# Routed experts: gate and up projected by one 512-wide matmul, their weights loaded in halves of the contraction

### What does this kernel compute?

```python
# every layer, behind the mixer sub-layer (D = 1024, T = 256, 64 experts, top 8, expert width F = 256, DEPTH = 2)
def swiglu(x, w_gate, w_up, w_down):
    return (jax.nn.silu(x @ w_gate) * (x @ w_up)) @ w_down
...
    idx, gates = route(ht, w_router, router_bias)          # 8 experts and gates for each token
...
    # each routed token: gate * swiglu(token, w_gate[e], w_up[e], w_down[e]), added up by token
...
for l in range(DEPTH):
...
    ffn = (swiglu(h, w_sh_gate[l], w_sh_up[l], w_sh_down[l])
           + routed_moe(h, w_router[l], router_bias[l], w_exp_gate[l], w_exp_up[l], w_exp_down[l]))
    x = layer_norm(DEEPNORM_ALPHA * x + g2 * ffn, ln2_g[l], ln2_b[l])
```

### What does the change do?

Gate and up weights of a slot lie side by side, and a new view `gate_up` gives for one contraction tile of 128 rows both as 2 x 256 columns. The two loops of 256-column matmuls become one loop of 512-column matmuls into a single PSUM bank, with half as many matmuls and weight loads. The weights are still loaded in two halves, but a half is now the first or the last four contraction tiles of both gate and up, so that each partition's contiguous run in HBM is 4 KB where it was 8 KB, and a half is released when half of the loop is done. ScalarE now waits for the whole projection before its silu. The down weights are laid out with the contraction in blocks of 128 rows (two runs of 4 KB for each partition, where it was one of 8 KB), and `mid` is transposed by contiguous columns.

```diff
@@ -206,6 +206,10 @@
         def down_w(s):
             return part_w(s, 2 * KT * F, KT * F).rearrange("p (k d) -> p k d", k=FT)
 
+        def gate_up(s):
+
+            return part_w(s, 0, 2 * KT * F).rearrange("p (q k f) -> p q k f", q=2, k=KT)
+
         ada = [ring[:, s * ADA_W:(s + 1) * ADA_W].rearrange("p (g n) -> p g n", g=4) for s in range(ADA_BUFS)]
         c32v = c32[:, :].rearrange("p (k n) -> p k n", k=KT)
 
@@ -341,7 +345,7 @@
         exp_ready probs_ready pT_done PT_ready pv_done pv_ready wout_in mix_done rows1_in rows2_in ln_stats
         ln_std cols_in t_ready h2A_ready h2D_ready first_link gates_ready table_warm back_done lo_ready order_read x1_ready x2_ready win_rest_in h2T_done router_in rbias_in logits_done esc_ready sh_up_done R_ready
         shsil_ready shmid_ready sel_ready sh_gate_done rank_done table_ready rg_ready
-        sh_landed gate_done S_ready gath_done hT_ready gu_done sil_ready mid_ready midT_done midT_ready down_done
+        sh_landed gu_half_done S_ready gath_done hT_ready gu_done sil_ready mid_ready midT_done midT_ready down_done
         ST_done ST_ready y0_ready y1_ready scat_done sh_free out_done ang_ready hi_ready y_free count_ready key_ready place_ready order_done gc_ready rc_ready pro_link
         ident_ready gates_split hi_copied hx_ready G_ready gT_done dve_link waits_passed dist_ready""".split()
         s = {n: sem(n) for n in names}
@@ -413,14 +417,15 @@
 
             def load_gate_up(l, half, slots, experts):
 
-                dst, w = ((gate_w, w_exp_gate), (up_w, w_exp_up))[half]
+                kts = slice(half * KT // 2, (half + 1) * KT // 2)
                 for slot, e in zip(slots, experts):
-                    src = w[ds(l, 1), ds(e, 1)].rearrange("a b (p k) f -> p (a b k) f", k=KT)
-                    sp.dma_start(dst(slot), src).then_inc(gu_landed[half][slot // 2], 16)
+                    for dst, w in ((gate_w, w_exp_gate), (up_w, w_exp_up)):
+                        src = w[ds(l, 1), ds(e, 1)].rearrange("a b (p k) f -> p (a b k) f", k=KT)
+                        sp.dma_start(dst(slot)[:, kts, :], src[:, kts, :]).then_inc(gu_landed[half][slot // 2], 16)
 
             def load_down(l, slots, experts):
                 for slot, e in zip(slots, experts):
-                    sp.dma_start(down_w(slot), w_exp_down[ds(l, 1), ds(e, 1)].rearrange("a b (p k) d -> p (a b k) d", k=FT)).then_inc(down_landed[slot // 2], 16)
+                    sp.dma_start(down_w(slot), w_exp_down[ds(l, 1), ds(e, 1)].rearrange("a b (k p) d -> p (a b k) d", p=P)).then_inc(down_landed[slot // 2], 16)
 
             def row(dst, src, sm_):
                 sp.dma_start(dst, src.to_broadcast([P, D])).then_inc(sm_, 16)
@@ -508,7 +513,7 @@
                     used = btab_value(sp, used_round + 1)
                     experts = [placed(sp, place + g) for g in range(2)]
                     slots = (2 * q, 2 * q + 1)
-                    sp.wait_ge(s["gate_done"], used)
+                    sp.wait_ge(s["gu_half_done"], used)
                     passed(sp)
                     load_gate_up(l, 0, slots, experts)
                     sp.wait_ge(s["gu_done"], used)
@@ -538,7 +543,7 @@
         def _(pe):
             mm = nc.tensor.matmul
             tr = nc.tensor.transpose
-            start_counts(pe, "gate_done gu_done midT_done ST_done scat_done", "gath_done gT_done down_done",
+            start_counts(pe, "gu_half_done gu_done midT_done ST_done scat_done", "gath_done gT_done down_done",
                          [s["sh_free"], *ada_used])
 
             pe.wait_ge(s["consts_in"], 16)
@@ -840,33 +845,30 @@
                     begin, end = end, btab_value(pe, rd + 1)
                     unit = P // len(slots)
                     for q in pairs:
-                        pe.wait_ge(gu_landed[0][q], loads[q] * 32)
+                        pe.wait_ge(gu_landed[0][q], loads[q] * 64)
                     passed(pe)
                     with pe.Fori(begin, end) as b:
 
                         pe.wait_ge(s["hT_ready"], (b + l + 1) * 2)
                         pe.wait_ge(s["y1_ready"], b)
                         passed(pe)
-
-                        def project(weights, bank):
-                            for kt in range(KT):
-                                for g, k in enumerate(slots):
-                                    last = mm(ps[unit * g:unit * g + unit, bank, 0:F], hTb[:, kt, unit * g:unit * g + unit],
-                                              weights(k)[:, kt, :], start=kt == 0, stop=kt == KT - 1)
-                            return last
-
-                        project(gate_w, B_F).then_inc(s["gate_done"], 1)
-                        for q in pairs:
-                            pe.wait_ge(gu_landed[1][q], loads[q] * 32)
-                        passed(pe)
-                        last = project(up_w, B_1)
+                        for kt in range(KT):
+                            if kt == KT // 2:
+                                last.then_inc(s["gu_half_done"], 1)
+                                for q in pairs:
+                                    pe.wait_ge(gu_landed[1][q], loads[q] * 64)
+                                passed(pe)
+                            for g, k in enumerate(slots):
+                                last = mm(ps[unit * g:unit * g + unit, B_F, :].rearrange("p (q f) -> p q f", q=2),
+                                          hTb[:, kt, unit * g:unit * g + unit], gate_up(k)[:, :, kt, :],
+                                          start=kt == 0, stop=kt == KT - 1)
                         last.then_inc(s["gu_done"], 1)
                         pe.wait_ge(s["S_ready"], b + 2 * l + 3)
                         gather(0)
                         pe.wait_ge(s["mid_ready"], b + 1)
                         pe.wait_ge(s["ST_ready"], b + l + 1)
                         for f in range(FT):
-                            last = tr(ps[:, B_T, f * P:(f + 1) * P], mid.rearrange("p (q k) -> p k q", k=FT)[:, f, :], ident)
+                            last = tr(ps[:, B_T, f * P:(f + 1) * P], mid[:, f * P:(f + 1) * P], ident)
                         last.then_inc(s["midT_done"], 1)
                         gather(1)
 
@@ -1032,7 +1034,7 @@
                 with act.Fori(0, NROUNDS) as r:
                     begin, end = blocks(act, r)
                     with act.Fori(begin, end) as b:
-                        act.wait_ge(s["gate_done"], b + 1)
+                        act.wait_ge(s["gu_done"], b + 1)
                         act.wait_ge(s["mid_ready"], b)
                         fn(sil, ps[:, B_F, 0:F], ACT.Silu).then_inc(s["sil_ready"], 1)
                         for half in range(2):
@@ -1416,11 +1418,10 @@
                     begin, end = blocks(dve, r)
                     with dve.Fori(begin, end) as b:
                         dve.wait_ge(s["sil_ready"], b + 1)
-                        dve.wait_ge(s["gu_done"], b + 1)
                         dve.wait_ge(s["midT_done"], b)
                         dve.wait_ge(s["ST_ready"], b + l + 1)
                         passed(dve)
-                        v.scalar_tensor_tensor(mid, ps[:, B_1, 0:F], gslot, sil, ALU.mult, ALU.mult).then_inc(s["mid_ready"], 1)
+                        v.scalar_tensor_tensor(mid, ps[:, B_F, F:2 * F], gslot, sil, ALU.mult, ALU.mult).then_inc(s["mid_ready"], 1)
                         dve.wait_ge(s["midT_done"], b + 1)
                         dve.wait_ge(s["down_done"], b * 2)
                         v.tensor_copy(midT.rearrange("p k n -> p (k n)"), ps[:, B_T, 0:FT * P]).then_inc(s["midT_ready"], 1)
```

### What does the profiler show before the change?

One profiled execution on the slowest core, in us unless ns is written; L12 is line 12 of the kernel. 1 busy time (PEld: TensorE's weight loads), 2 busy tenths in 40 slices (PEclk: granted clock), 3 DMA queues, 4 the chain that ended last, 5 costly groups with the idle time before them and its releaser, 6 DMA issues.

```text
span 1374.1 us, 28722 instructions
## 1 busy us (share of the span) xinstructions
PE 1274.6 (93%) x9625; PEld 790.0 (57%) x9625; DVE 466.1 (34%) x1098; ACT 247.3 (18%) x511; POOL 158.0 (11%) x587
## 2 busy tenths in 40 slices
PE   3889999899799999999688999999999999999994
PEld 0465576566466665666346557666666666656662
DVE  1533542223222222232652354232323223223235
ACT  0134121111111111111112412111111111111111
POOL 0000021111111111121000002012111111211110
PEclk8999999999899999999889999999999999999997
DMA  9993859999999999999998394859989999999991
GB/s 345 376 374 136 368 189 422 420 421 421 421 421 421 420 421 420 396 390 410 397 370 320 125 367 165 340 232 410 421 344 422 421 420 421 421 421 395 389 414 41
DMA packets 77326, 496.32 MB, mean 361 GB/s; under 512 B 12072, under 2 KB 12080, under 8 KB 21440
## 3 DMA queue, kind: packets, MB, share of 16 engines
q1 hardware_dynamic: 77248, 495.16, 88.7%
HBM read 494.04 MB, written 1.08 MB: 360 GB/s over the span
## 4 chain that ended last, share of the span: by engine, by line
PE 85%; DVE 5%; DMA 5%; issue 2%; SPq 2%; ACT 1%; POOL 0%; DVEq 0%; ACTq 0%; POOLq 0%
PE ps L854 30%; PE ps L876 15%; PE ps L786 9%; PE ps L897 8%; PE ps L796 4%; PE ps L719 4%; DMA ring<-in_w_ada 3%; PE ps L590 2%; PE ps L742 2%; DVE flex L1196 1%; PE ps L654 1%; DMA ring<-in_w_exp_gate 1%; PE ps L561 1%; PE ps L822 1%; PE ps L869 1%
## 5 line engine op out<-in xcount | busy, mean ns | idle before, releaser
L854 PE MATMUL ps<-ring,w 128*64 128x256 f32 (+1 forms) x3776 | 424.4, 383 | 2.4 <-ACT w L1023 1.8
L854 PEld LDWEIGHTS ps<-ring,w 128*64 128x64 f32 (+1 forms) x3776 | 268.7, 127 | 72.8 <-issue 15.8
L876 PE MATMUL ps<-ring,w 128*64 128x512 f32 (+1 forms) x944 | 215.0, 597 | 0.0
L854 PE MATMUL ps<-flex,w 128*32 128x256 f32 x736 | 167.1, 386 | 19.1 <-issue 17.9
L854 PE MATMUL ps<-w 128*32 128x256 f32 x736 | 167.6, 386 | 0.0
L1423 DVE SCALAR_TENSOR_TENSOR w<-ps,w 128x256 f32<-128x256 f32 x59 | 28.6, 484 | 388.9 <-PE ps L854 388.9
L786 PE MATMUL ps<-hx,scat 128*128 128x512 f32 x488 | 143.2, 417 | 0.9 <-issue 0.9
L1410 DVE CAST scat<-ps 128x512 fp32r<-128x512 f32 x118 | 81.6, 692 | 164.5 <-PE ps L876 164.5
L1017 ACT ACTIVATE w<-ps 128x512 f32<-128x512 f32 x122 | 72.9, 598 | 300.4 <-PE ps L786 300.4
L854 PEld LDWEIGHTS ps<-flex,w 128*32 128x32 f32 x736 | 80.1, 111 | 75.1 <-issue 32.6
L897 PE MATMUL ps<-scat 128*128 128x512 f32 x472 | 123.3, 403 | 0.0
(11 more groups left out here) (227 smaller groups left out, 1230.1 us busy)
## 6 DMA issues: line engine op xcount, KB each, us to landing
ring<-in_w_exp_gate SPq DMA_DIRECT2D x88, 1024.0 KB, 18.2
ring<-in_w_exp_up SPq DMA_DIRECT2D x88, 1024.0 KB, 20.7
ring<-in_w_exp_down SPq DMA_DIRECT2D x88, 1024.0 KB, 21.1
ring<-in_w_ada SPq DMA_DIRECT2D x48, 1024.0 KB, 10.3
flex<-in_w_exp_gate SPq DMA_DIRECT2D x20, 1024.0 KB, 11.7
w<-in_w_exp_gate SPq DMA_DIRECT2D x20, 1024.0 KB, 14.6
flex<-in_w_exp_up SPq DMA_DIRECT2D x20, 1024.0 KB, 13.3
w<-in_w_exp_up SPq DMA_DIRECT2D x20, 1024.0 KB, 16.3
```

Of the source, the lines that this page charges most:

```text
L854: last = mm(ps[unit * g:unit * g + unit, bank, 0:F], hTb[:, kt, unit * g:unit * g + unit], weights(k)[:, kt, :], start=kt == 0, stop=kt == ...
L876: last = mm(ps[unit * g:unit * g + unit, bank, :], midT[:, f, unit * g:unit * g + unit], down_w(k)[:, f, half * 512:(half + 1) * 512], sta ...
```

### How long did it take before?

| | us |
|---|---|
| median of 3 runs | 1375.86 (1374.37 to 1376.28) |
| profiled execution, own time | 1375.86 |
| its span in the profile | 1374.1 |
| TensorE matmul busy | 1274.6 (93% of the span) |
| TensorE weight load busy (overlaps the matmuls) | 790.0 (57%) |
| VectorE busy | 466.1 (34%) |
| ScalarE busy | 247.3 (18%) |

### What happened to the run time?

New time over old: 1.0178, so slower.

| | before | changed |
|---|---|---|
| median of 4 runs | 1375.66 us | 1400.59 us |
| range | 1374.37 to 1376.28 us | 1398.73 to 1402.54 us |
| span in the profile | 1374.1 us | 1399.4 us |
| matmuls and weight loads, each | 9625 | 7001 |
| DMA packets | 77326 | 130559 |

The changed kernel takes 1.0178 times as long (95% interval 1.0164 to 1.0193), 24.9 us more.

The account below looks back on a forecast made before the run. The prediction took TensorE to bound about 45 of 59 expert blocks, with transfers binding as well in layer 0. It added 11 us for the silu and 1 us for transfers to 1375.9: about 1388 us, range 1376 to 1401.

Parts of the forecast that it names:

- the term for the transfers: Weight loads in layer 0: same bytes and release points but 4 KB runs; 1 us added, up to 10 us in the range.
- the term for the silu: Before the transposes of each expert block: silu and product outlast the first gather, 0.25 us a block, 11 us in all.
- layer 1 was taken to wait for TensorE alone: Layer 1's expert blocks: TensorE is what they wait for, its matmuls filling 50 of 50 us in a stretch.
- 45 blocks: Of the 59 expert blocks, the count taken as bound by TensorE, over which 0.25 us each makes 11 us.
- The wide matmul brings nothing: Gate and up projection: eight 512-column passes take 7.16 us against 7.13 us for 16 of 256 columns; nothing won.

### Why was the prediction right in its direction and too small in its size?

The prediction forecast 1388 us, 12 us slower, in a range up to 1401. Measured were 1400.59 us, 24.9 us slower: the direction held, and the change was twice the forecast. The range held by 0.4 us, which is luck: the term for the transfers came out beyond the room left for it, and the term for the silu below its size.

**The main cause is that the weights come in contiguous runs of 4 KB instead of 8 KB.** With loads in 4 KB runs put alone into the kernel before, it took 1392.66 us, 17.0 us more, and full stretches moved 409 GB/s instead of 421. With the down weights alone in such runs (a third of the bytes, in as many transfers as before), it took 4.3 us more at 417 GB/s. So for the down weights the length of the run is shown to be the cause. For gate and up, whose transfers also doubled in number, the rate says the same: 409 GB/s for a third of the bytes and 421 for the rest give the measured 417, and with all loads in 4 KB runs it was 409. That gate and up cost 12.7 us, more than twice the down part's 4.3 us, stays open. From the rates, one of 16 DMA engines spends 8192 / (421/16) = 311 ns on 8 KB as one packet and 2 x 4096 / (409/16) = 320 ns as two, so a further packet costs about 9 ns, an estimate from these two rates.

The Trainium skill, DMA: Bandwidth & Descriptors, "Why small descriptors are slow (HBM only)", names a fixed overhead of about three cycles for each packet inside a DMA engine. The 9 ns estimated above fit a cost for each packet; that this is the mechanism, no run here shows.

**The step that failed: the term for the transfers.** It was set at 1 us with room for 10, since a stretch with 4 KB rows in it had shown 406 GB/s among other possible causes. It measured 17.0 us. Two things explain the miss. The slower rate was not multiplied by the length of the full stretches: layer 0's transfers fill the engines through most of its 456 us of blocks, and 3% of that is about 13 us; with the 4 KB runs alone layer 0's blocks took 10.8 us more. And layer 1 was taken to wait for TensorE alone because its matmuls filled 50 of 50 us between 1100 and 1150 us. The same row had the DMA engines at a share of 1.01 and 421 GB/s. Both were full there, so the transfers had no slack to lose: with the 4 KB runs alone layer 1 waited 6.8 us for one gate transfer and took 6.2 us more. Over both layers the blocks of that run grew by 17.0 us, of which 14.0 us are longer waits for weights; after the wait of 6.8 us the granted clock was 0.53 for 5 us, where the kernel before has 1.00, and a rough estimate from the granted clock puts such losses in the blocks at some 5 us more than before.

**The silu on TensorE's path: mechanism right, size roughly right.** The prediction had silu and product at 1.28 us against 1.13 us of gathering, plus a weight load that could no longer run ahead: 0.25 us in a block. The changed kernel shows 1.19 us and transposes of 0.44 us instead of 0.23, together 0.27 us. Over 45 blocks the prediction made 11 us of it. With the silu's wait moved alone the kernel took 1382.49 us, 6.9 us more. Its profile shows 8.5 us in layer 1's 31 blocks, 0.27 us each, and only 4.0 us in layer 0's 28, where 4.1 us went into shorter waits for weights. Even these 4.0 us are gained back between the layers in this profile, where TensorE waits for other weights: a later projection begins at 741.3 us where the kernel before has 741.2. So only the 31 blocks of layer 1 told in it, where the prediction counted 45.

**The wide matmul brings nothing: right.** The prediction put eight 512-column passes at 7.16 us against 7.13 us for sixteen of 256 columns. They take 7.08 us, where blocks of the kernel before show 7.06 to 7.13. With late silu and 4 KB runs but the narrow matmuls the kernel took 1399.27 us, not to be told from the 1400.59 us of the change. Half of the gate and up projections' weight loads fell away (the kernel's weight-load time sank from 790.0 to 632.3 us), and no time was won by it.

**How the parts add.** 6.9 and 17.0 us make 23.9 of 24.9 us, and both together without the wide matmul measured 23.7. That they add so well is partly chance: the silu's delay shortens waits for weights (6.8 us in layer 1 with the runs alone, 2.4 us with both), and the piece between the layers varies from 196.4 to 200.5 us in these kernels' profiles: with the silu late alone it was 3.3 us shorter than before, in the changed kernel it was not (199.8 against 199.7).

**Why the short runs can't simply be taken back.** The wide matmul reads gate and up together to its end, so early release needs halves by contraction, and these have 4 KB runs. With the gate and up weights loaded whole again the changed kernel reached 421 GB/s, but took 1415.9 us, with 41.2 us of waits for up weights: the gate slots were refilled only behind the whole projection, and each round began only when both halves had landed.

### What carries over to other kernels?

Where a windows row shows both the matmuls and the DMA engines full, do not count on slack in either; here 3% of rate cost 17.0 us, so multiply the rate's change by the length of the full stretch before calling it small. Before two loops are fused, look at what their order had been giving for free: here a silu under the second loop, and a release in the middle with long contiguous runs. Fewer weight loads and matmuls need not save time: eight passes of 512 columns took as long here as sixteen of 256.

### What did the runs show of the hardware that was not expected?

Two transfers to 64 partitions each are far slower than one to 128. With the gate and up loads of the kernel before cut into two transfers of 64 partitions each, runs still 8 KB, the DMA engines stayed at a share of 1.01 to 1.02 and moved 226 to 243 GB/s instead of 421 in three stretches, and the kernel took 2069.4 us. The Trainium skill, SBUF — State Buffer, "Door 1: The DMA port swizzle (why `[64,N]` ≈ `[32,N]`)", says that bandwidth follows the number of the 16 SBUF ports that the partitions reach, and that partitions 0 to 63 reach half of them. The trace agrees, with 243 GB/s in a stretch that holds down parts of 128 partitions too; that the two halves, one behind the other in the queue, did not fill each other's ports is what surprised.

The load of a stationary operand (the one that TensorE holds while the other streams past) with a stride of two float32 columns is slower than a contiguous one. The source view of the transposes of `mid`, first of the kernel before (stride of two), then of the changed one:

```profile
L869 PEld LDWEIGHTS ps<-const,w x118: 194/197/220, 205.9 to 1345.6; 128*128 128x128 f32 x118
```

```profile
L871 PEld LDWEIGHTS ps<-const,w x118: 137/139/143, 206.2 to 1370.9; 128*128 128x128 f32 x118
```

The load takes 139 ns instead of 197. It told only where the load was not run ahead: with the silu late, the pair of transposes held the chain for 0.50 us with the stride and for 0.44 us without; with the early silu it was 0.23 and 0.22 us.
